# Gate and up products of a SwiGLU as seven half-size products (Strassen)

### Which function is being tuned?

```python
u = rms_norm(h, g_attn);  z = u @ w_in
...
h = h + jnp.concatenate([ya, yd], axis=-1) @ w_out
u2 = rms_norm(h, g_ffn)
h = h + (silu(u2 @ w_gate) * (u2 @ w_up)) @ w_down
gate = sigmoid(rms_norm(h, g_ple) @ w_ple_gate)
h = h + gate * rms_norm(p @ w_ple_proj, g_ple_out)
```

### What does the change do?

Gate and up of two neighbouring f tiles are each one block: a 2 x 2 of f tiles by contraction halves (the raw weight tile, 16 slices x 256) times a 2 x 2 of contraction halves by token runs. Strassen's form makes the four results out of seven products of 8 slices each in the place of eight. The first three pairs of f tiles of the first half stay plain (blocks 0 to 5); meanwhile VectorE makes the normed input and its five sums (U1, U2, U5, U6, U7) from h, loaded from DRAM again. In the other blocks VectorE makes five weight sums a block, some into `ext`, some in place; products m3, m4 go into banks P, Q, ScalarE copies these out, and m5, m2 are accumulated onto them; m1 goes into X, is copied, and m7 accumulated onto it; m6 goes into Y. GpSimd adds the copies, VectorE combines copies and banks into the four results. The norm's factor is no longer multiplied in after the product, except in the plain blocks. The normed input of the second half is made during the down projection of the first. Memory is laid out anew: the w_down tiles are loaded as half tiles into three buffers, wpp and pT of the last stage are loaded before the second down projection, and rstd3 and the second half's norm factor are kept in DRAM in between.

```diff
+        NSTD = 3
+        NBLK = NF
+
+        RC = [15, 15, 14]
+        WC = [11, 11, 10]
...
+        ORDER7 = ('m3', 'm4', 'm5', 'm2', 'm1', 'm6', 'm7')
+        std = lambda hf, blk: hf == 0 and blk < 2 * NSTD
+        sb_of = lambda hf, blk: hf * (NBLK - 2 * NSTD) + blk - (0 if hf else 2 * NSTD)
...
+            def plain_block(blk):
+                w.wait_ge(*raw_ready(0, blk))
+                for f2 in range(2):
+                    bb = [4 * (blk % 2) + 2 * f2 + t for t in range(2)]
+                    settle(bb[0])
+                    settle(bb[1])
                     for k in range(16):
-                        if f == 0:
-                            if hf == 0:
-                                w.wait_ge(s_u, 2 * k + 1)
-                            else:
-                                w.wait_ge(d_u, 64)
+                        w.wait_ge(s_u, k + 1)
                         for t in range(2):
-                            mm = pe.matmul(ps[gb[t]], lhsT=wg[gi % 2][:, k, (f % 2) * 128:(f % 2) * 128 + 128],
+                            mm = pe.matmul(ps[bb[t]], lhsT=raw[blk % 3][:, k, f2 * 128:f2 * 128 + 128],
                                            rhs=uF[:, k, t * 512:t * 512 + 512], start=k == 0, stop=k == 15)
                             if k == 15:
-                                mm.then_inc(s_gate, 1)
-                                free[gb[t]] = (s_t1, F * 2 + t + 1)
-                    if F == 0:
+                                mm.then_inc(s_std, 1)
+                                free[bb[t]] = (s_sev, 4 * blk + 2 * f2 + t + 1)
+                    if blk == 0 and f2 == 0:
                         w.wait_ge(s_haccv, 2)
                         for i in range(4):
-                            w.wait_ge(*free[4 + i])
+                            settle(4 + i)
                             pe.matmul(ps[4 + i], lhsT=ones_f[:], rhs=rall[:, i * 512:i * 512 + 512], start=True,
-                                      stop=True).then_inc(s_r1m, 1)
-                            free[4 + i] = (s_r1l, i + 1)
-                    w.wait_ge(d_wu[gi % 2], 16 * (gi // 2 + 1))
-                    w.wait_ge(*free[ub[0]])
-                    w.wait_ge(*free[ub[1]])
-                    for k in range(16):
-                        for t in range(2):
-                            mm = pe.matmul(ps[ub[t]], lhsT=wu[gi % 2][:, k, (f % 2) * 128:(f % 2) * 128 + 128],
-                                           rhs=uF[:, k, t * 512:t * 512 + 512], start=k == 0, stop=k == 15)
-                            if k == 15:
-                                mm.then_inc(s_up, 1)
-                                free[ub[t]] = (s_t2, F * 2 + t + 1)
+                                      stop=True).then_inc(s_rm, 1)
+                            free[4 + i] = (s_rl, i + 5)
+
+            def seven_block(hf, blk):
+                sb, gi = sb_of(hf, blk), hf * 22 + blk // 2
+                W, E = raw[blk % 3], ext[blk % 2]
+                P, Q, X, Y = [4 * (blk % 2) + i for i in range(4)]
+
+                def product(bank, weights, c0, k0, u, first, done):
+                    for k in range(8):
+                        mm = pe.matmul(ps[bank], lhsT=weights[:, k0 + k, c0:c0 + 128], rhs=u[:, k, :], start=first and k == 0,
+                                       stop=done and k == 7, skip_group_check=True)
+                    mm.then_inc(s_prod, 1)
+
+                w.wait_ge(s_comb, 2 * sb + 2)
+                w.wait_ge(s_uc, 8 * (hf + 1))
+                settle(P)
+                product(P, W, 128, 0, U11, True, False)
+                settle(Q)
+                product(Q, W, 0, 8, U22, True, False)
+                w.wait_ge(s_snap, 3 * sb + 1)
+                product(P, W, 128, 8, U5, False, True)
+                w.wait_ge(s_snap, 3 * sb + 2)
+                product(Q, W, 0, 0, U2, False, True)
+                settle(X)
+                product(X, E, 0, 16, U1, True, False)
+                settle(Y)
+                product(Y, E, 0, 0, U6, True, True)
+                w.wait_ge(s_snap, 3 * sb + 3)
+                product(X, E, 0, 8, U7, False, True)
+                free[P] = (s_w, 2 * sb + 1)
+                free[Q] = (s_w, 2 * sb + 2)
+                free[Y] = (s_c, 2 * sb + 1)
+                free[X] = (s_c, 2 * sb + 2)
+
+            def copy_of(hf, blk, i, idx):
+                sb = sb_of(hf, blk)
+                w.wait_ge(s_prod, 7 * sb + idx)
+                act.activation(out=set_of(hf, blk)[2][sb % 2][i], in_=ps[4 * (blk % 2) + i], func=AF.Copy).then_inc(s_snap, 1)
+
...
+                    copy_of(hf, blk, 0, 1)
+                    if blk % 2 == 1 and not std(hf, blk - 1):
+                        for c, v in ((3, 1), (0, 2)):
+                            w.wait_ge(s_c, 2 * sb - 2 + v)
+                            act.activation(out=sl[c], in_=sl[c], func=AF.Silu).then_inc(s_sil, 1)
+                    copy_of(hf, blk, 1, 2)
+                    if blk % 2 == 0:
+                        w.wait_ge(s_a, 4 * gi)
+                        for c, i in ((2, 0), (1, 1)):
+                            w.wait_ge(s_prod, 7 * sb + 3 + i)
+                            act.activation(out=sl[c], in_=ps[4 * (blk % 2) + i], func=AF.Silu).then_inc(s_sil, 1)
+                    copy_of(hf, blk, 2, 5)
...
+            def weight_sums(hf, blk):
+                sb = sb_of(hf, blk)
+                W, E = raw[blk % 3], ext[blk % 2]
+                w.wait_ge(*raw_ready(hf, blk))
+                if hf == 0 and sb < 2:
+                    w.wait_ge(d_ht[2], 16 * HTC[2])
+                    w.wait_ge(s_haccv, 2)
+                elif hf == 1 and blk == 0:
+                    w.wait_ge(s_wdh, 16)
+                elif hf == 1 and blk == 1:
+                    w.wait_ge(s_dn, 30)
+                else:
+                    w.wait_ge(s_prod, 7 * (sb - 1))
+                dve.tensor_tensor(out=E[:, 0:16, :], in0=W[:, :, 0:128], in1=W[:, :, 128:256], op=ALU.add).then_inc(s_comb, 1)
+                dve.tensor_tensor(out=E[:, 16:24, :], in0=W[:, 0:8, 0:128], in1=W[:, 8:16, 128:256], op=ALU.add)
+                w.wait_ge(s_comb, 2 * sb + 1)
+                dve.tensor_tensor(out=W[:, 0:8, 128:256], in0=W[:, 0:8, 128:256], in1=W[:, 8:16, 128:256], op=ALU.subtract)
+                dve.tensor_tensor(out=W[:, 8:16, 0:128], in0=W[:, 8:16, 0:128], in1=W[:, 0:8, 0:128],
+                                  op=ALU.subtract).then_inc(s_comb, 1)
+
+            def norm_u(hf, kk):
+                src, tmp = hr[hf][kk % 2], utmp[hf][kk % 2]
+                w.wait_ge(d_hr[kk % 2], 32 * (hf * 4 + kk // 2 + 1))
+                w.wait_ge(s_rs, 2 * hf + 6)
+                if hf == 1:
+                    w.wait_ge(d_r1, 32)
+                    w.wait_ge(s_prod, 7 * sb_of(1, 0))
+                rs = rall[:, 0:HT] if hf == 0 else rs1
+                for o, k2, t in ((U11[:, kk, :], 0, 0), (tmp[0], 0, 1), (tmp[1], 1, 0), (U22[:, kk, :], 1, 1)):
+                    k = kk + 8 * k2
+                    dve.scalar_tensor_tensor(out=o, in0=src[k2][:, t * 512:t * 512 + 512], scalar=cst[:, C_GFFN + k:C_GFFN + k + 1],
+                                             in1=rs[:, t * 512:t * 512 + 512], op0=ALU.mult, op1=ALU.mult).then_inc(s_un, 1)
+                w.wait_ge(s_un, 32 * hf + 4 * kk + 4)
+                a11, a21, a12, a22 = U11[:, kk, :], tmp[0], tmp[1], U22[:, kk, :]
+                dve.tensor_tensor(out=U1[:, kk, :], in0=a11, in1=a22, op=ALU.add)
+                dve.tensor_tensor(out=U2[:, kk, :], in0=a21, in1=a22, op=ALU.add)
+                dve.tensor_tensor(out=U5[:, kk, :], in0=a11, in1=a12, op=ALU.add)
+                dve.tensor_tensor(out=U6[:, kk, :], in0=a21, in1=a11, op=ALU.subtract)
+                dve.tensor_tensor(out=U7[:, kk, :], in0=a12, in1=a22, op=ALU.subtract).then_inc(s_uc, 1)
+
+            def product(blk, gi, c, x, sil_no):
+                f, t = 2 * (blk // 2) + c // 2, c % 2
+                w.wait_ge(s_sil, 4 * gi + sil_no)
+                dve.tensor_tensor(out=aT[:, f, t * 512:t * 512 + 512], in0=x, in1=set_of(gi // 22, blk)[0][c], op=ALU.mult).then_inc(s_a, 1)
+
+            KK = {0: (0, 1), 1: (2,), 2: (3, 4), 3: (5,), 4: (6, 7), 5: ()}
+                for blk in range(NBLK):
+                    gi, sb, up = hf * 22 + blk // 2, sb_of(hf, blk), blk % 2
+                    sl, ut, sn = set_of(hf, blk)
+                    B = [ps[4 * up + i] for i in range(4)]
+                    if std(hf, blk):
+                        for c in range(4):
+                            r = rall[:, c % 2 * 512:c % 2 * 512 + 512]
+                            w.wait_ge(s_std, 4 * blk + c + 1)
+                            w.wait_ge(s_rs, c % 2 + 5)
+                            o = ut[c % 2] if up else sl[c]
+                            dve.tensor_tensor(out=o, in0=B[c], in1=r, op=ALU.mult).then_inc(s_sev, 1)
+                            if up:
+                                w.wait_ge(s_sev, 4 * blk + c + 1)
```

(151 more changed lines are left out.)

253 lines of the change are left out of this document (111 added, 142 removed).

### What did one profiled run look like?

One profiled execution on the slowest core, in us unless ns is written; L12 is line 12 of the kernel. 1 busy time (PEld: TensorE's weight loads), 2 busy tenths in 40 slices (PEclk: granted clock), 3 DMA queues, 4 the chain that ended last, 5 costly groups with the idle time before them and its releaser, 6 DMA issues.

```text
span 3345.9 us, 48705 instructions; the slowest of 8 cores (3333.8 to 3345.9 us)
## 1 busy us (share of the span) xinstructions
PE 3188.3 (95%) x17500; PEld 1570.1 (47%) x17500; DVE 1201.8 (36%) x2159; ACT 945.4 (28%) x1674; POOL 496.5 (15%) x464
## 2 busy tenths in 40 slices
PE   5889899999889999999999999999999999998999
PEld 2445555656454444444444444444444444443444
DVE  6777555555562122222222000122222221000555
ACT  4676566666673330000000011100000001111111
POOL 4412211111112320000000011100000001111333
PEclk8999999999999999999999999999999999999999
DMA  8312110100335874444443866444444437555863
GB/s 216 85 44 46 30 34 21 34 21 21 65 118 151 210 189 79 76 76 76 76 76 68 188 148 147 121 84 76 76 76 76 76 68 146 132 136 115 236 167 109
DMA packets 80696, 333.62 MB, mean 100 GB/s; under 512 B 8304, under 2 KB 16752, under 8 KB 60624
## 3 DMA queue, kind: packets, MB, share of 16 engines
q0 software_dynamic: 24160, 177.68, 30.4%
q1 hardware_dynamic: 56304, 152.83, 14.1%
HBM read 441.04 MB, written 66.58 MB: 152 GB/s over the span
## 4 chain that ended last, share of the span: by engine, by line
PE 83%; DVE 6%; issue 3%; DMA 3%; ACT 2%; SPq 1%; POOL 0%; DVEq 0%; ACTq 0%; POOLq 0%
PE psall L735 18%; PE psall L752 18%; PE psall L766 17%; PE psall L700 7%; PE psall L565 6%; PE psall L784 6%; PE psall L650 3%; PE psall L632 3%; PE psall L585 2%; DMA arena<-w_down 2%; DVE arena L997 1%; DMA arena<-xT 1%; PE psall L801 1%; SPq L1452 1%; DMA arena<-hbuf 1%
## 5 line engine op out<-in xcount | busy, mean ns | idle before, releaser
L735 PE MATMUL psall<-arena 128*128 128x512 bf16 x2816 | 622.1, 379 | 0.0
L752 PE MATMUL psall<-arena 128*128 128x512 bf16 x2816 | 622.1, 379 | 0.0
L766 PE MATMUL psall<-arena 128*128 128x512 bf16 x2816 | 610.3, 380 | 6.8 <-DMA arena<-w_down 6.8
L565 PE MATMUL psall<-arena 128*128 128x512 bf16 x1600 | 478.6, 382 | 10.9 <-DVE arena L997 9.6
L766 PEld LDWEIGHTS psall<-arena 128*128 128x128 bf16 x2816 | 275.7, 98 | 341.0 <-issue 10.5
L752 PEld LDWEIGHTS psall<-arena 128*128 128x128 bf16 x2816 | 275.6, 98 | 332.5 <-issue 0.6
L735 PEld LDWEIGHTS psall<-arena 128*128 128x128 bf16 x2816 | 275.5, 98 | 332.3
L923 ACT ACTIVATE arena<-arena 128x512 f32<-128x512 f32 x176 | 110.9, 630 | 1096.0 <-DVE arena L1149 1096.0
L872 ACT ACTIVATE arena<-psall 128x512 bf16<-128x512 f32 (+3 forms) x640 | 316.3, 533 | 182.7 <-PE psall L632 173.5
L1151 DVE TENSOR_TENSOR arena<-psall,arena 128x512 f32<-128x512 f32 x176 | 120.7, 686 | 547.7 <-PE psall L752 547.7
L650 PE MATMUL psall<-arena 128*128 128x129 bf16 x2176 | 226.2, 221 | 25.3 <-DVE arena L1064 22.8
(11 more groups left out here) (148 smaller groups left out, 2445.0 us busy)
## 6 DMA issues: line engine op xcount, KB each, us to landing
arena<-w_gate POOLq DMA_DIRECT2D x44, 1024.0 KB, 9.2
arena<-w_up POOLq DMA_DIRECT2D x44, 1024.0 KB, 9.7
arena<-w_down POOLq DMA_DIRECT2D x32, 1408.0 KB, 12.9
hbuf<-arena SPq DMA_DIRECT2D x64, 512.0 KB, 9.6
arena<-hbuf SPq DMA_DIRECT2D x64, 512.0 KB, 11.6
arena<-w_in POOLq DMA_DIRECT2D x17, 1024.0 KB, 9.8
arena<-xT SPq DMA_DIRECT2D x16, 1024.0 KB, 9.4
arena<-xT SPq DMA_DIRECT2D x32, 512.0 KB, 5.8
```

The source lines that it names most:

```text
L565: mm = pe.matmul(ps[b], lhsT=wB[wi % 3][:, k, c0:c0 + 128], rhs=uT[:, k, tc * 512:tc * 512 + 512], start=k == 0, stop=k == 15)
L735: mm = pe.matmul(ps[gb[t]], lhsT=wg[gi % 2][:, k, (f % 2) * 128:(f % 2) * 128 + 128], rhs=uF[:, k, t * 512:t * 512 + 512], start=k == 0, s ...
L752: mm = pe.matmul(ps[ub[t]], lhsT=wu[gi % 2][:, k, (f % 2) * 128:(f % 2) * 128 + 128], rhs=uF[:, k, t * 512:t * 512 + 512], start=k == 0, s ...
L766: mm = pe.matmul(ps[bb[t]], lhsT=wd[di % 2][:, f, :], rhs=aT[:, f, t * 512:t * 512 + 512], start=f == 0, stop=f == NF - 1)
```

### How long did it take before?

| | before |
|---|---|
| median of 3 runs | 3346.52 us (3344.95 to 3349.12) |
| profiled execution, its own time | 3347.42 us |
| its span on the slowest core | 3345.9 us |
| PE (TensorE matmul) busy | 3188.3 us, 95% |
| DVE (VectorE) busy | 1201.8 us, 36% |
| ACT (ScalarE) busy | 945.4 us, 28% |
| POOL (GpSimd) busy | 496.5 us, 15% |
| gate products (L735), up products (L752) | 622.1 us each, 2816 matmuls each, no idle time before them |
| down products (L766) | 610.3 us, 2816 matmuls |
| granted TensorE clock, mean of the core | 0.992 |

### What was expected?

TensorE was taken to set the pace in gate and up, at 216 ns a product. 3346.5 - 142 (fewer products) + 9 (stall) - 10 (waits gone) gave about 3204, plus 6 for small waits: 3210 us, 8 in 10 between 3195 and 3245.

### Faster or slower?

New time over old: 0.9737, so faster.

The change makes the kernel faster: 0.9737 of the time before, 95% interval 0.9703 to 0.9771. Its undisturbed runs took 3253.18, 3254.61 and 3269.28 us beside 3346.9 us (median) of the kernel before; a fourth, in which the cores of one die had a lower clock, is left out of the ratio. The forecast was 3210 us, range 3195 to 3245: right in direction, about 48 us too fast (0.9737 x 3346.5 = 3258.5). On the median core of the traces the span fell by 100.6 us where 136 were forecast. The rest of the 48 us lies in the spread: the slowest core stands 13 us above the median where it stood 6 us above it before, and one of the three runs took some 15 us longer than the other two.

A forecast was written before the change was run, and what follows sets the result against it.

The forecast's parts named there:

- Main cause of the measured gain: Gate and up, TensorE: 82 of 88 blocks take 56 products for 64, saving 1.73 us each, 142 us in all.
- The other engines fit: Gate and up: VectorE's added work, likely 6 to 9 us a block, at worst 11.5, fits into TensorE's 12.1 us.
- the rival by which slow bf16 sums (11.8 us a block) make VectorE the limit: Gate and up: bf16 sums slowed beside GpSimd, VectorE needs 15.9 us a block, about 3520 us; chance of slower 0.04.
- The stall behind the plain blocks: After the last plain block VectorE evicts and multiplies before making the sums TensorE needs: about 9 us, once.
- The step that failed: Earlier loads of pT and w_down half tiles mostly remove waits of 10.4 and 6.8 us; 10 us counted.
- the 6 us that the forecast allowed for small waits between products: Allowance of 6 us on top of about 3204 us, for small waits at the new boundaries.
- Credit for pT: The wait for pT should mostly go through its earlier load; part of the 10 us counted for two waits.

### Why was the prediction right on the products and wrong on the time?

**Main cause of the measured gain: right.** The kernel is faster because TensorE, which sets the pace in gate and up, runs 56 matmuls in the place of 64 in 82 of 88 blocks. The forecast was that each such block saves eight products of 216 ns, 142 us over 82 blocks, all on the path, less one stall of about 9 us. The two gate and up stages fell by 56.4 and 75.2 us, 131.6 us together. The second half's 44 blocks took 532.6 us, 12.1 us each where a plain block takes 13.8, with no gap between the products.

**The other engines fit: right.** The fear was that VectorE's extra work paces the stage. The weight sums take 3.81 us a block where 3.5 were estimated, ScalarE's copies 0.60 us each, and TensorE waits for a copy once, 0.6 us (core 6). VectorE is busy 324 of 532 us in the second gate and up stage, so the rival by which slow bf16 sums (11.8 us a block) make VectorE the limit did not come about.

**The stall behind the plain blocks: right in cause, its size partly by luck.** About 9 us were forecast, while VectorE evicts the last plain block and makes the first weight sums. TensorE waited 6.2 us there, for those sums, and ran at a mean granted clock of 0.86 in the 12 us around it, which the forecast did not have. The first half's stage is 9 us longer than 6 blocks of 13.8 us, 38 of 12.1 us and the 3.4 us that it had beside its blocks before (554.8 - 542.6 - 3.4).

**The step that failed: the weight loads of the down projection.** The forecast credited 10 us, because half tiles of w_down and an earlier load of pT should take away two waits of the kernel before (10.4 and 6.8 us on its slowest core). It put what else the new order of loads does at nothing, without a reason. In their place the two down projections, the same matmuls, grew by 15.2 and 15.8 us, from 305 to 320 us (medians of the cores). That is most of the distance to the forecast, and it has two causes of the same kind, the order in which loads are issued:

- In the second half GpSimd issues the first weights of the gated embedding, w_pp and pT, 3 MB in SBUF, between two half tiles of w_down. The half tile behind them landed 34.3 us after its issue (core 6), and TensorE waited 11 to 18 us. With those three loads alone moved into the middle of the stage the half tiles landed in at most 14.5 us on any core, the stage took 303.9 us on every core, and the kernel 0.9669 of the time before. The Trainium skill says in "DMA: Bandwidth & Descriptors", section "SWDGE vs HWDGE vs iDMA", that only one queue is allocated to DMAs issued from GpSimd. The trace fits one queue: the three landed 16.6, 29.4 and 37.4 us after issues that were close together, and the half tile, issued some 8 us behind them, after all three.
- In the first half SyncE's step became a serial loop: VectorE adds a tile of the down projection to h and norms a pair of slices of the second half's input, SyncE waits for that norm to load the next pair of h again (the reload), and only behind that issues the load of h for the next tile. A step took mostly 20 to 24 us where TensorE needs 19. GpSimd issues the next half tile of w_down behind its addition of the squares of such a late tile, 8.5 us after the end of the tile on the slowest core, and it lands some 12 us later. TensorE waited 9 to 17 us in five to seven pieces, and the granted clock fell behind them. With SyncE's load of h put ahead of the reload and VectorE's norm one tile earlier, and not a byte less moved, the stage took 304.0 to 312.2 us in the place of 317.4 to 326.7, though half tiles landed hardly sooner (median 12.6 us against 12.8 on core 6). With the reload cut to a sixteenth it took 303.9 to 305.3 us: VectorE's additions came every 19.0 us and half tiles landed sooner (8.3 to 10.5 us), and that run can't tell which of the two did it. The half tile's load alone put ahead of the addition of the squares cured four of eight cores (303.9 or 304.0 us).

With all three orders mended the kernel took 0.9592 of the time before, 3210 us on the scale of 3346.5 us, against 0.9737 for the change. The two down projections then took 303.9 to 308.4 and 303.9 us, 303.9 to 309.9 and 304.0 to 308.6 us before, so the half tiles, their three buffers and the added traffic cost these stages next to nothing by themselves. That the sum then meets the forecast is partly luck: of the 10 us credited some 4 arrive (0.6, 1.2 and 2.3 us in the two down projections and the gated embedding; medians of the cores, on another chip than before), 4.6 us are lost at the end, and the 6 us that the forecast allowed for small waits between products were hardly needed.

**Credit for pT: wrong size.** The wait for pT (6.6 to 10.8 us a core) did go, yet the stage gained 4.5 us (267.5 to 263.0). Behind that wait stood another: the first output additions need h, whose load lands 43 to 45 us into the stage in both kernels. TensorE waited 1.9 to 5.4 us for that before and waits 6.8 to 12.5 us now. Taking away a wait is worth only the distance to the next one on the same path; this one was even paid for with the 11 to 18 us above.

**What stays open.** The stretch from the last matmul to the end grew by 4.4 to 4.6 us on every core; a drain, GpSimd's last instruction but for two semaphore events, took 8.4 us where it took 3.7. The cause is open. So is why h, which the first half's input is made of, lands late on some cores behind the plain blocks: with all three orders mended, two cores took 7 us longer there, and on one of these TensorE waited 13.4 us in the place of 6.2 behind VectorE, which waited 14.6 us for h.

### What carries over to other kernels?

When a change frees one engine on the path, list the loads that it reorders, and price each by what stands ahead of it in its issuing queue and by what the issuing engine waits for before, not by its own landing time. Keep a prefetch that isn't needed soon behind the loads that are, and an issue that needs one condition ahead of an instruction that waits for another. Before crediting a wait that goes away, look in the chain for the wait that comes right behind it.

### What did the runs show of the hardware?

A bf16 addition on VectorE from SBUF is stretched when GpSimd adds at the same time: the same sum (L1244) took 0.68 us with GpSimd idle and 1.76 us beside its addition, in two neighbouring blocks. Timeline after, core 6:

```profile
1468.87 0.68 DVE L1244 TENSOR_TENSOR arena<-arena 128x1024 bf16<-128x1024 bf16 x1
...
1470.02 1.26 POOL L1481 TENSOR_TENSOR arena<-arena 128x512 f32<-128x512 f32 x1 [3.19 <-ACT arena L982]
...
1482.10 1.73 POOL L1481 TENSOR_TENSOR arena<-arena 128x512 f32<-128x512 f32 x1 [3.18 <-ACT arena L982]
1482.62 1.76 DVE L1244 TENSOR_TENSOR arena<-arena 128x1024 bf16<-128x1024 bf16 x1
```

The sum here ends only some 0.5 us after GpSimd's does (1484.38 and 1483.83 us), and GpSimd's own took 1.73 us in the place of 1.26. The Trainium skill says in "SBUF — State Buffer", section "Who interferes with whom", that a VectorE instruction with two SBUF inputs contends with a GpSimd instruction that reads SBUF; the trace agrees. In this kernel it cost no time, since VectorE isn't the limit of the stage (busy 324 of 532 us).

Eight matmuls in a row into one PSUM bank, with ScalarE copying the sum out and further products accumulated onto it afterwards, kept the pace of 216 ns: 44 blocks of 56 took 532.6 us.
